# A hybrid layer with a mixture of experts on one core: order of the dense work, the gathering of token rows, and seven weight places

## The chip, the cores and the metric

The kernel runs on one core of a Trainium2 chip. A core has TensorE (matmuls into PSUM banks), VectorE, ScalarE, GpSimd (POOL) and SyncE (SP), which here issues the loads of the weights. The metric is device microseconds of one execution of the whole program.

## The reference

One layer over 320 tokens (256 of a prompt, 64 of a sample), D = 1024, in fp32: three branches out of one projection, mixed by gates, and then a mixture of experts.

```
xn = RMSNorm(x);  z = xn @ w_in            # 1024 x 10248
mLSTM: 4 heads of 256, causal conv over q and k, chunk scan, gates i and f
gMLP:  u * (w_s @ layernorm(gelu(gv)) + b_s), 4 groups of channels
memory attention: 4 heads over 256 memory tokens, mem @ w_mem_k, mem @ w_mem_v
x = x + (sum_b sigmoid(gate_b) * (branch_b @ w_br_b)) @ w_out
xf = RMSNorm(x)
group  = top 1 of 4   of xf @ w_router_group + b
expert = top 2 of the group's 8   of xf @ w_router_expert + b
x = x + sum over the two: p * ((silu(xf @ w_gate) * (xf @ w_up)) @ w_down)
y = RMSNorm(x);  further outputs: memory keys and values, mLSTM states, gv rows
```

There are 32 experts of 3 MB each (gate, up and down of 1024 x 256), all of which are read.

## The kernel before

Every product is made of fp32r parts. ScalarE copies a weight unit of 1 MB rounded to fp32r (the high part, L961 for dense units, L972 for expert units), VectorE subtracts that from the unit (the rest, L1331 and L1340), and TensorE sums three products of high and low parts. These two copies are called the split here. The activations are split in the same way.

The **dense half** has 63 units of 256 weight columns, which SP loads into a ring of two places. `make_steps` (L63 to L200) writes a list of steps; each engine walks the same list and does its own share of each step: TensorE the matmuls, ScalarE and VectorE what takes the sums out of PSUM and the small work. So a step's position in the list sets where its instructions stand in each engine's queue. Projections use a ring of four PSUM banks (`pj`), the small products one of four (`ms`), the transposes behind w_out three (`hx`). `early` holds the steps between the units of w_mem_k and w_mem_v; `gates` is one of them, and ScalarE makes the logarithm and exponential of the gate rows in it. The units of q and k (`qk`) have one attention event after each of 16 projections: transposed keys (`ka`), scores (`sc`), transposed probabilities (`pt`), the product with the values (`av`). On VectorE the convolution of a projection stands in the next `qk` step, and `behind_event` sets the split of a unit after that step's event. POOL copies the 64 sample tokens into `pair_v`, `pair_gv` and `pair_mix`, with which TensorE projects them; `pair_gv` is made in `heads_done`, after the outputs of the mLSTM states.

The w_out units add the residual (`res`), tile by tile of 128 tokens, and each unit brings transposes of normalised rows (`hnT`) and router products (`logits`) for two chunks of the unit before.

**Routing.** The 36 router columns are the stationary side (L595), so the logits lie as 36 rows by 320 tokens; ScalarE copies them and TensorE transposes them back (L791). VectorE finds the group with max and max_index, TensorE counts each token's place in its group (L795 to L800), and VectorE makes one-hot matrices `og` of 128 slots for each of the four groups (L1319). `gather` multiplies the split token rows `hn_h` and `hn_l` with them, 48 matmuls of 512 columns (L827), and ScalarE copies the result into `xg`, the tokens of all groups. `slot_weights` (L838) brings the experts' weights to the slots. If a group has more than 128 tokens, the whole is repeated in a loop. `keep_busy` (L572) issues matmuls without a use while TensorE would wait.

The **expert half** walks 32 experts: `gate_up` (L863), `hidden_T` (L873), `down` (L885), and after the eight experts of a group `scatter` (L902) adds the outputs to the token rows. Its 96 units of 1 MB go through six places (`NS`, `SLOT_AT`). The places are former buffers of the dense half, so `load_unit` (L500) waits, for each of the first loads, for the last reader of what stood there: the last place, for instance, for the gather,

```
                if u == NS - 1:
                    sp.wait_ge(m_gather, NQ * (lv + 1))
```

and every later load waits for the unit six before it to be used. SP issues the loads in this order.

## Time and profile before

| | |
|---|---|
| time, median of 3 runs | 910.92 us (907.49 to 911.32) |
| profiled execution | 915.64 us, span 913.8 us |
| TensorE, matmuls | 864.6 us busy, 95% of the span |
| TensorE, weight loads | 774.6 us |
| VectorE | 608.9 us, 67% |
| ScalarE | 488.3 us, 53% |
| POOL | 56.4 us |

The rows below are of this profiled execution, and their times count from the start of its span. Matmuls are pipelined, so a row of them may overlap the next a little. Idle time in brackets is that of the engine before the row, with the instruction that ended it.

### The profile page before, as it was taken

To read this page: it belongs to the slowest core of one execution; us is meant where nothing else is said; L and a number is where in the kernel's file an instruction comes from. 1 tells how busy PE (TensorE), PEld (TensorE's weight loads), DVE (VectorE), ACT (ScalarE), POOL (GpSimd) and SP (SyncE) were. 2 spreads that over 40 slices of the span, in tenths; PEclk is the share of its full clock that TensorE was granted. 3 is DMA by queue.
4 is the path that set the end of the run, shared out by engine and by line. 5 is a ranking of instruction groups with operands and counts; after the bars stand their busy time and mean duration, and the time that the engine had idled before them with its cause. 6 is when DMAs were issued, how large, how long until landed. Compare 5 with 4: busy or idle time off the path is not lost. (4 is left out here: it accounts for less than half of the span.)

```text
span 913.8 us, 12998 instructions
## 1 busy us (share of the span) xinstructions
PE 864.6 (95%) x5185; PEld 774.6 (85%) x5185; DVE 608.9 (67%) x827; ACT 488.3 (53%) x634; POOL 56.4 (6%) x118
## 2 busy tenths in 40 slices
PE   5989999989999998999999998999999999999994
PEld 5988989979988987999999997788777877887882
DVE  4565467763344256687655556768878988898875
ACT  5555466654423234453333343877677667677753
POOL 3302011120011011000000000000000000000000
PEclk9999999989999999999999999999999999999998
DMA  8846443324466857844446552149999999999961
GB/s 260 236 149 230 121 135 104 104 77 135 138 85 111 151 92 142 183 139 152 140 135 230 165 195 103 47 173 344 354 334 354 340 346 332 351 340 348 346 224 61
DMA packets 99236, 182.94 MB, mean 200 GB/s; under 512 B 5369, under 2 KB 71169, under 8 KB 99169
## 3 DMA queue, kind: packets, MB, share of 16 engines
q1 hardware_dynamic: 95264, 171.47, 59.5%
q0 software_dynamic: 3104, 8.39, 3.6%
q10 hardware_dynamic: 800, 2.18, 0.9%
q8 instruction: 44, 0.72, 0.4%
q14 instruction: 24, 0.19, 0.1%
HBM read 176.18 MB, written 5.82 MB: 199 GB/s over the span
## 5 line engine op out<-in xcount | busy, mean ns | idle before, releaser
L1331 DVE TENSOR_TENSOR unit_r<-arena,unit_r 128x2048 fp32r<-128x2048 f32 x63 | 144.5, 2293 | 173.1 <-ACT unit_r L961 173.1
L1340 DVE TENSOR_TENSOR w_r<-arena,w_r 128x2048 fp32r<-128x2048 f32 x96 | 218.8, 2288 | 41.1 <-ACT w_r L972 40.7
L566 PE MATMUL pj<-xn_r,unit_r 128*128 128x320 f32 x1536 | 235.3, 311 | 1.9 <-issue 1.6
L566 PEld LDWEIGHTS pj<-xn_r,unit_r 128*128 128x128 f32 x1536 | 225.6, 188 | 8.0 <-issue 5.5
L972 ACT ACTIVATE w_r<-arena 128x2048 fp32r<-128x2048 f32 x96 | 183.6, 1916 | 39.9 <-DMA arena<-in_w_exp_up 19.9
L863 PE MATMUL pj<-w_r,xg 128*128 128x512 f32 x768 | 191.0, 398 | 0.0
L863 PEld LDWEIGHTS pj<-w_r,xg 128*128 128x128 f32 x768 | 141.9, 189 | 30.6
L961 ACT ACTIVATE unit_r<-arena 128x2048 fp32r<-128x2048 f32 x63 | 120.3, 1909 | 36.3 <-DMA arena<-in_w_in 11.6
L885 PE MATMUL pj<-w_r,hidT 128*128 128x512 f32 x384 | 93.2, 391 | 3.5 <-DVE hidT L1695 1.9
L885 PEld LDWEIGHTS pj<-w_r,hidT 128*128 128x128 f32 x384 | 71.5, 188 | 20.9 <-DVE w_r L1340 4.5
L566 PE MATMUL pj<-br_r,unit_r 128*128 128x320 f32 x384 | 59.8, 311 | 1.7 <-issue 1.5
L566 PEld LDWEIGHTS pj<-br_r,unit_r 128*128 128x128 f32 x384 | 56.6, 188 | 3.3 <-issue 3.2
L634 PE MATMUL pj<-unit_r,mn_r 128*128 128x256 f32 x384 | 51.3, 295 | 7.0 <-DVE unit_r L1335 3.5
L634 PEld LDWEIGHTS pj<-unit_r,mn_r 128*128 128x128 f32 x384 | 49.5, 202 | 7.9 <-issue 6.6
L566 PE MATMUL pj<-unit_r,xn_r 128*128 128x256 f32 x384 | 49.1, 287 | 0.0
L566 PEld LDWEIGHTS pj<-unit_r,xn_r 128*128 128x128 f32 x384 | 47.6, 195 | 0.4 <-issue 0.3
L1215 ACT ACTIVATE hidT<-ms 128x256 fp32r<-128x256 f32 x32 | 12.3, 384 | 43.5 <-PE ms L873 43.4
L566 PE MATMUL pj<-u_r,unit_r 128*128 128x320 f32 x192 | 28.8, 309 | 0.0
L566 PEld LDWEIGHTS pj<-u_r,unit_r 128*128 128x128 f32 x192 | 28.3, 188 | 0.0
L1347 DVE SCALAR_TENSOR_TENSOR arena<-arena,prT 128x323 f32<-128x323 f32 x48 | 27.0, 562 | 1.7
L1109 ACT ACTIVATE arena<-pj 128x320 f32<-128x320 f32 x24 | 10.1, 430 | 29.8 <-PE pj L566 29.8
L652 PE MATMUL pj<-unit_r,mix_r 128*128 128x256 f32 x192 | 24.5, 284 | 0.0
(356 smaller groups left out, 839.8 us busy)
## 6 DMA issues: line engine op xcount, KB each, us to landing
arena<-in_w_in SPq DMA_DIRECT2D x40, 1024.0 KB, 5.4
arena<-in_w_exp_gate SPq DMA_DIRECT2D x64, 512.0 KB, 4.5
arena<-in_w_exp_up SPq DMA_DIRECT2D x64, 512.0 KB, 5.9
arena<-in_w_exp_down SPq DMA_DIRECT2D x64, 512.0 KB, 5.1
arena<-in_w_mem_k SPq DMA_DIRECT2D x4, 1024.0 KB, 7.1
arena<-in_w_mem_v SPq DMA_DIRECT2D x4, 1024.0 KB, 7.2
arena<-in_w_br_mem SPq DMA_DIRECT2D x4, 1024.0 KB, 5.0
arena<-in_w_br_mlstm SPq DMA_DIRECT2D x4, 1024.0 KB, 4.9
```

What stands on the lines that cost most here:

```text
L566: last = mm(bank_of(s)[0:out_rows, 0:out_cols], l, r, start=k == 0, stop=k == len(pairs) - 1)
L634: last = mm(b[:, 0:256], mn_r[:, p, k, a[1] * 128:a[1] * 128 + 128], w[:, q, k, :], start=k + m == 0, stop=k == KC - 1 and m == 2)
L652: last = mm(b[0:n, 0:256], mix_r[:, p, k, t0:t0 + n], w[:, q, k, :], start=k + m == 0, stop=k == KC - 1 and m == 2)
L863: last = mm(pj[:, x % 2, :].rearrange("p (h n) -> p h n", h=2), xg[:, k0 + k, xp, g * SLOTS:(g + 1) * SLOTS], w[:, wp, k, :, :], start=k0 ...
L885: last = mm(pj[:, 2 + half, :], hidT[:, x % 2, xp, c, :], w_r[u % NS][:, wp, c * D + half * 512:c * D + half * 512 + 512], start=e == 0 an ...
L961: af(unit_r[n % RING][:, 0, :], ringw[:, n % RING, :], ACT.Copy).then_inc(u_hi, 1)
L972: af(w_r[u % NS][:, 0, :], raw_w[u % NS], ACT.Copy).then_inc(m_hi, 1)
L1109: af(sg[:, k % 2, :], b[:, 0:T], ACT.Sigmoid).then_inc(free, 1)
L1215: af(hidT[:, x % 2, 0, :, :].rearrange("p a b -> p (a b)"), ms[:, x % 2, 0:DE], ACT.Copy).then_inc(m_hth, 1)
L1331: v.tensor_tensor(unit_r[n % RING][:, 1, :], ringw[:, n % RING, :], unit_r[n % RING][:, 0, :], ALU.subtract).then_inc(u_lo, 1)
L1340: v.tensor_tensor(w_r[u % NS][:, 1, :], raw_w[u % NS], w_r[u % NS][:, 0, :], ALU.subtract).then_inc(m_lo, 1)
L1347: ins = v.scalar_tensor_tensor(o, r[:, j:j + CONVW], prT[:, P_CW + 16 * j + c:P_CW + 16 * j + c + 1], o, ALU.mult, ALU.add)
```

## The change

- `gates` is cut in two: the logarithm and exponential become a step `gates_log` one place later.
- Convolution, probabilities and the split of a unit become steps of their own (`conv`, `probs`, `unit_split`) and stand behind each attention event.
- In the w_out units the transposes and router products stand one tile later, and the variance is a step `moe_var`.
- The router products are three matmuls of 36 columns for each chunk, straight into token rows; copy and transposes back go. The group is found by comparison with the maximum and a weighted row of numbers instead of max_index.
- The gather matmuls, the split of the token rows and their zero fills go. SP writes the normalised token rows to memory (`x_rows`) in three pieces. TensorE multiplies token numbers with the one-hots (`slot_tokens`), VectorE copies the numbers, and POOL gathers 128 rows of each group by an indirect DMA into `xrow`, where the token rows stood. Eight transposes for each group (`slot_rows_T`), ScalarE's rounded copy and VectorE's rest bring them into one of two places `xg`. Group 0 comes before the experts, after 14 fill matmuls; groups 1 to 3 after experts 5, 9 and 17. `slot_weights` stands after the first `gate_up`.
- Seven places for expert units: the seventh is where part of the gathered tokens stood; place 5 now waits for the last dense split, place 6 for the last router product, and each later load for the unit seven before it.
- On POOL `pair_gv` stands after the outputs of the third head.

The core of the diff:

```diff
-NS = 6
+NS = 7
...
-NQ = 2 * KC
+ROWS_AT = {5: 1, 9: 2, 17: 3}
...
-             xT(0), xT(1), xT(2), lambda: None, lambda: step("gates"), x_rest(0), x_rest(1), x_rest(2),
+             xT(0), xT(1), xT(2), lambda: None, lambda: step("gates"), lambda: (step("gates_log", ring=None, eng=None), x_rest(0)()), x_rest(1), x_rest(2),
...
+            if c:
+                step("conv", c - 1, ring=None, eng=None)
+            if f is sc:
+                step("probs", h, 0, ring=None, eng=None)
+                step("probs", h, 1, ring=None, eng=None)
+            if c % 2:
+                step("unit_split", n, ring=None, eng=None)
...
-            if u and j < 2:
+            if u and j >= 1:
                 for c in (2 * u - 2, 2 * u - 1):
-                    if j == 0:
+                    if j == 1:
...
+    step("moe_var", ring=None, eng=None)
...
-        SLOT_AT = (BR0, XN0, Q0, Q0 + 2 * UW, SP0 + 2 * UW, RING0)
+        SLOT_AT = (BR0, XN0, Q0, Q0 + 2 * UW, SP0 + 2 * UW, RING0, B0 + 2 * UW)
...
-        xg = rounded("xg", B0, KC, 2, G * SLOTS)
+        xrow = at(XS, 3, D)
+        xg = [rounded(f"xg{k}", B0 + k * 2 * KC * SLOTS, KC, 2, SLOTS) for k in range(2)]
...
+                        for j, i in enumerate(RES_ORDER[3]):
+                            t0, n = TILES[i]
+                            sp.wait_ge(s_xs, 3 + 9 + j + 1)
+                            sp.dma_start(x_rows[t0:t0 + n, :], xs_tm[0:n, i, :]).then_inc(s_rows, 16)
                         sp.wait_ge(ready["pj"], NPJ)
+                    elif u == 5:
+                        sp.wait_ge(u_lo, len(UNITS))
+                    elif u == 6:
+                        sp.wait_ge(s_logits, 1)
...
-                    last = mm(ms[:, 3, 0:T], wrow[:, c * (G + E):c * (G + E) + 128], hnT[:, c, :], start=c == 0, stop=c == KC - 1)
+                    for i, (t0, n) in enumerate(TILES):
+                        last = mm(ms[0:n, 3, i * 64:i * 64 + G + E], hnT[:, c, t0:t0 + n], wr[:, c, :], start=c + i == 0, stop=c == KC - 1, skip_group_check=True)
                     if c == KC - 1:
                         last.then_inc(s_logits, 1)
+                        keep_busy(8)
...
-                elif kind == "lgt":
-                    pe.wait_ge(s_lgT, 1)
-                    for i, (t0, n) in enumerate(TILES):
-                        last = tr(b[0:n, i * 128:i * 128 + 128], lgT[:, t0:t0 + n], ident[:, :])
...
-                for q in range(NQ):
-                    c, part = q % KC, q // KC
-                    if q == KC:
-                        pe.wait_ge(s_hnl, 3 * lv + 6)
-                    if q >= 4:
-                        pe.wait_ge(m_xg, NQ * lv + q - 3)
+                    pe.wait_ge(s_tokid, 1)
+                for g in range(G):
+                    pe.wait_ge(m_onehot, G * lv + g + 1)
+                    b = pj[:, 0, :] if g else ms[:, 3, :]
                     for i in range(3):
-                        if q == 0:
-                            pe.wait_ge(m_onehot, 3 * lv + i + 1)
-                        last = mm(gather_banks[q % 4], hn_r[part][:, i, c, :], og[:, i, :, :].rearrange("p g s -> p (g s)"), start=i == 0, stop=i == 2)
-                    last.then_inc(m_gather, 1)
+                        last = mm(b[:, 2 * g:2 * g + 2], og[:, i, g, :], tokid[:, i, :], start=i == 0, stop=i == 2)
+                    if g in (0, G - 1):
+                        last.then_inc(m_slot, 1)
+
+            def slot_rows_T(lv, g):
+
+                if g == 0:
+                    until(pe, m_yl, 2 * G * lv)
+                elif g == 1:
+                    pe.wait_ge(m_ohT, G * lv + G)
+                elif g == 3:
+                    pe.wait_ge(m_add, 6 * G * lv + 6)
+                pe.wait_ge(m_row[g], 16 * lv + 16)
+                banks = pj if g == 0 else ms
+                cols_of = xrow[:, g % 3, :].rearrange("s (p k) -> s k p", k=KC)
+                for half in range(2):
+                    for k in range(4):
+                        last = tr(banks[:, 2 + half, k * 128:(k + 1) * 128], cols_of[:, 4 * half + k, :], ident[:, :])
+                    last.then_inc(m_rowT, 1)
...
-                if x == 0:
-                    pe.wait_ge(m_xg, NQ * lv + (NQ - 4 if part == "A" else NQ))
+                if x % EPG == 0:
+                    pe.wait_ge(m_xgl, 2 * (G * lv + g) + (1 if part == "A" else 2))
...
+                    if g < 2:
+                        pe.wait_ge(m_xgl, 2 * (G * lv + g + 2) + 2)
...
-                gather(lv)
-                slot_weights(lv)
+                slot_tokens(lv)
+                if isinstance(lv, int):
+                    keep_busy(14)
+                slot_rows_T(lv, 0)
                 for x in range(E):
                     g, e = x // EPG, x % EPG
                     gate_up(lv, x, "A")
+                    if x == 0:
+                        slot_weights(lv)
...
+                    if x in ROWS_AT:
+                        slot_rows_T(lv, ROWS_AT[x])
...
-                elif kind == "gates":
+                elif kind == "gates_log":
...
-                        hn_high(i, 0, 96)
...
+            def slot_x_high(lv, g):
+                if g >= 2:
+                    act.wait_ge(m_used, NU * lv + AT[EPG * (g - 1) - 1, "B"] + 1)
+                banks = pj if g == 0 else ms
+                for half in range(2):
+                    act.wait_ge(m_rowT, 2 * (G * lv + g) + half + 1)
+                    af(xg[g % 2][:, 4 * half:4 * half + 4, 0, :], banks[:, 2 + half, :].rearrange("p (k s) -> p k s", s=SLOTS), ACT.Copy).then_inc(m_xgh, 1)
...
-            def hn_rest(i, p0, p1, value):
-                n = TILES[i][1]
-                dve.wait_ge(s_hnh, value)
-                v.tensor_tensor(hn_l[0:n, i, :, p0:p1], xs_tm[0:n, i, KC * p0:KC * p1].rearrange("t (p k) -> t k p", k=KC), hn_h[0:n, i, :, p0:p1],
-                                ALU.subtract).then_inc(s_hnl, 1)
+            def token_onehots(g0, g1):
+
+                for g in range(g0, g1):
+                    v.tensor_tensor(og[:, :, g, :], slotno[:, :].unsqueeze(1).to_broadcast([128, 3, SLOTS]),
+                                    key[:, :, g:g + 1].to_broadcast([128, 3, SLOTS]), ALU.is_equal).then_inc(m_onehot, 1)
+
+            def slot_index(lv, k):
+
+                dve.wait_ge(m_slot, 2 * lv + k + 1)
+                if k == 0:
+                    v.tensor_copy(slot_token[:, 0:1], ms[:, 3, 0:1]).then_inc(m_index, 1)
+                else:
+                    v.tensor_copy(slot_token[:, 1:G], pj[:, 0, 0:2 * G].rearrange("p (g a) -> p g a", a=2)[:, 1:G, 0]).then_inc(m_index, 1)
+
+            def slot_x_rest(lv, g):
+                banks = pj if g == 0 else ms
+                for half in range(2):
+                    dve.wait_ge(m_xgh, 2 * (G * lv + g) + half + 1)
+                    x_ = xg[g % 2][:, 4 * half:4 * half + 4, :, :]
+                    v.tensor_tensor(x_[:, :, 1, :], banks[:, 2 + half, :].rearrange("p (k s) -> p k s", s=SLOTS), x_[:, :, 0, :], ALU.subtract).then_inc(m_xgl, 1)
...
-                if unit_due(kind, a) is not None:
-                    unit_second_part(unit_due(kind, a))
...
-                elif kind == "qk" and a[0] >= 1:
-                    conv(a[0] - 1)
+                elif kind == "conv":
+                    conv(a[0])
...
+                    link(v.tensor_reduce(gmax[:, :, 0:1], lg[:, :, 0:G], axis=AX.X, op=ALU.max))
+                    link(v.tensor_tensor(cand[:, :, 0:G], lg[:, :, 0:G], gmax[:, :, 0:1].to_broadcast([128, 3, G]), ALU.is_equal))
+                    dve.wait_ge(s_const, 2)
+                    link(v.tensor_tensor(cand[:, :, 0:G], cand[:, :, 0:G], iog[:, :, :], ALU.mult))
+                    link(v.tensor_reduce(first, cand, axis=AX.X, op=ALU.max))
+                    v.tensor_tensor(ohg, cand[:, :, 0:G], first.to_broadcast([128, 3, G]), ALU.is_equal).then_inc(s_route, 1)
+                elif kind == "ranks":
+                    ins = v.scalar_tensor_tensor(key, b[:, 0:3 * G].rearrange("p (i g) -> p i g", g=G), 1.0, ohg, ALU.add, ALU.mult)
                     ins.then_inc(free, 1)
-                    dve.wait_ge(*done("lgt"))
-                    link(v.tensor_copy(group8[:, :, 0:G], lg[:, :, 0:G]))
-
-                    for i in range(3):
-                        ins = v.max(gmax[:, i, :], group8[:, i, :])
-                    link(ins)
-                    for i in range(3):
-                        ins = v.max_index(gidx[:, i, :], gmax[:, i, :], group8[:, i, :])
-                    link(ins)
-                    link(v.tensor_copy(gid, gidx[:, :, 0:1]))
-                    dve.wait_ge(s_const, 2)
-                    v.tensor_tensor(ohg, iog[:, :, :], gid.to_broadcast([128, 3, G]), ALU.is_equal).then_inc(s_route, 1)
+                    dve.wait_ge(*done("ranks"))
+                    token_onehots(0, 2)
+                    slot_index(0, 0)
+                    token_onehots(2, G)
...
+                    slot_index(0, 1)
...
-                elif kind == "heads_done":
-                    pool.wait_ge(*done("num", 3, 2))
-                    pair_samples(pair_gv, xn_r)
...
+                    elif seq == 1 and h == 2:
+                        pool.wait_ge(*done("kt", 2, 1))
+                        pool.wait_ge(*done("ss", 2))
+                        pair_samples(pair_gv, xn_r)
...
+            def gather_rows(lv):
+
+                for k in range(G):
+                    if k < 2:
+                        pool.wait_ge(m_index, 2 * lv + k + 1)
+                    elif k == 3:
+                        pool.wait_ge(m_rowT, 2 * G * lv + 2)
+                    pool.indirect_dma_start(xrow[:, k % 3, :], None, x_rows, bass.IndirectOffsetOnAxis(slot_token[:, k:k + 1], 0)).then_inc(m_row[k], 16)
```

The first piece of order is ScalarE's queue where the gate rows are made, in the second unit of w_mem_v; L1044 (after: L1050) copies a projection, L1026 and L1027 (after: L1032 and L1033) are the exponential and the logarithm, L961 (after: L973) is the high part of the next unit. Before:

```order
L1044 ACTIVATE arena<-pj,rs 128x256
L1026 ACT_TABLE_LOAD
L1026 ACTIVATE arena<-arena 4x320
L1027 ACT_TABLE_LOAD
L1027 ACTIVATE arena<-arena 4x320
L1044 ACTIVATE arena<-pj,rs 128x256
L961 ACTIVATE unit_r_53<-arena 128x2048
```

After:

```order
L1050 ACTIVATE arena<-pj,rs 128x256 x2
L973 ACTIVATE unit_r_53<-arena 128x2048
L1032 ACT_TABLE_LOAD
L1032 ACTIVATE arena<-arena 4x320
L1033 ACT_TABLE_LOAD
L1033 ACTIVATE arena<-arena 4x320
L1050 ACTIVATE arena<-pj,rs 128x256 x2
```

The two functions and their table loads now stand behind the copy and the split that stood behind them.

The second piece is VectorE's queue at the last head of the attention. Ahead of both stands the maximum of the first row of scores (`nmx<-ms 128x2`); the exponentials and their sums `sume` come from ScalarE. L1344 and L1347 (after: L1351 and L1354) are the convolution, L1335 (after: L1342) is the rest of the product of the head before, L1331 (after: L1338) the rest of a unit. Before:

```order
L1449 RECIPROCAL rse<-sume 128x2
L1451 TENSOR_SCALAR arena<-arena,rse 128x256 x2
L1446 TENSOR_REDUCE nmx<-ms 64x1
L1449 RECIPROCAL rse<-sume 64x1
L1451 TENSOR_SCALAR arena<-arena,rse 64x256
L1344 COPY arena<-stT 128x3
L1347 SCALAR_TENSOR_TENSOR arena<-arena,prT 128x323 x3
L1335 TENSOR_TENSOR br_r<-ms,br_r 128x2x256
L1335 TENSOR_TENSOR br_r<-ms,br_r 128x2x64
L1331 TENSOR_TENSOR unit_r_53<-arena,unit_r_53 128x2048
L1344 COPY arena<-stT 128x3
L1347 SCALAR_TENSOR_TENSOR arena<-arena,prT 128x323 x3
```

After:

```order
L1451 TENSOR_REDUCE nmx<-ms 64x1
L1351 COPY arena<-stT 128x3
L1354 SCALAR_TENSOR_TENSOR arena<-arena,prT 128x323 x3
L1457 RECIPROCAL rse<-sume 128x2
L1459 TENSOR_SCALAR arena<-arena,rse 128x256 x2
L1457 RECIPROCAL rse<-sume 64x1
L1459 TENSOR_SCALAR arena<-arena,rse 64x256
L1342 TENSOR_TENSOR br_r<-ms,br_r 128x2x256
L1342 TENSOR_TENSOR br_r<-ms,br_r 128x2x64
L1351 COPY arena<-stT 128x3
L1354 SCALAR_TENSOR_TENSOR arena<-arena,prT 128x323 x3
L1338 TENSOR_TENSOR unit_r_53<-arena,unit_r_53 128x2048
```

The second maximum stands ahead of the first reciprocal, one convolution stands between them, and the other has changed places with the split; behind each piece comes the copy of the transposed probabilities (L1458, after: L1466).

The third piece is POOL's queue at its end, with the outputs of the last head's states. Before:

```order
L1877 DMA out_mlstm_C_prompt<-arena 128x2x256
L1878 DMA out_mlstm_n_prompt<-arena 128x2x1
L1877 DMA out_mlstm_C_sample<-arena 128x2x256
L1878 DMA out_mlstm_n_sample<-arena 128x2x1
L1796 COPY pair_gv<-xn_r 128x8x64 x2
L1888 DMA out_gmlp_v_sample<-arena 64x1024
L1796 COPY pair_mix<-mix_r 128x8x64 x2
L1883 MEMSET hn_h 64x1024
L1885 MEMSET hn_l 64x1024
```

After:

```order
L1805 COPY pair_gv<-xn_r 128x8x64 x2
L1883 DMA out_mlstm_C_prompt<-arena 128x2x256
L1884 DMA out_mlstm_n_prompt<-arena 128x2x1
L1883 DMA out_mlstm_C_sample<-arena 128x2x256
L1884 DMA out_mlstm_n_sample<-arena 128x2x1
L1893 DMA out_gmlp_v_sample<-arena 64x1024
L1805 COPY pair_mix<-mix_r 128x8x64 x2
L1902 DMA arena<-x_rows,slot_token 128x1024 x4
```

`pair_gv` stands ahead of the four output DMAs, the zero fills of `hn_h` and `hn_l` are gone, and four indirect DMAs (L1902) stand at the end.

## Rows read from the trace of the kernel before

**Rows 1.** the page's 40 slices: granted clock in tenths, GB/s of all loads
```profile
PEclk9999999989999999999999999999999999999998
GB/s 260 236 149 230 121 135 104 104 77 135 138 85 111 151 92 142 183 139 152 140 135 230 165 195 103 47 173 344 354 334 354 340 346 332 351 340 348 346 224 61
```

**Rows 2.** stretches: us, PE, PEld, DVE, ACT, POOL, PEclk, DMA, GB/s
```profile
175.00:200.00 25.00, 21.01 (x119) 19.34 (x118) 15.71 (x31) 13.95 (x34) 2.46 (x8) 0.86 0.27 85
604.32:897.40 293.08, 285.62 (x1266) 229.11 (x1265) 245.62 (x181) 200.84 (x166) 0.00 (x0) 1.00 0.92 325
```

**Rows 3.** timeline, gate rows: start, us, what, count, [idle before <- releaser]
```profile
47.90 9.02 PE L634 MATMUL pj<-unit_r,mn_r 128*128 128x256 f32 x72
...
59.57 10.35 PE L634 MATMUL pj<-unit_r,mn_r 128*128 128x256 f32 x72 [2.65 <-DVE unit_r L1331]
```

**Rows 4.** timeline, the last head of the attention
```profile
178.88 2.73 PE L726 MATMUL ms<-arena 128*128 128x256 f32 x16
...
182.66 0.47 ACT L1054 ACTIVATE arena<-ms,nmx 64x256 f32<-64x256 f32 x1 [1.26 <-issue]
...
186.83 0.89 DVE L1335 TENSOR_TENSOR br_r<-ms,br_r 128x512 fp32r<-128x512 f32 x2 [1.19 <-ACT br_r L1060]
...
191.14 1.74 DVE L1347 SCALAR_TENSOR_TENSOR arena<-arena,prT 128x323 f32<-128x323 f32 x3
...
193.58 5.35 PE L726 MATMUL ms<-arena 128*128 128x256 f32 x16 [3.99 <-DVE arena L1458]
```

**Rows 5.** timeline, the first gv unit
```profile
357.68 0.73 POOL L1877 DMA_DIRECT2D out_mlstm_C_prompt<-arena  x1 [24.13 <-ACT arena L1103]
...
361.69 1.17 POOL L1796 CAST pair_gv<-xn_r 128x512 fp32r<-128x512 f32 x2
...
363.01 3.28 PE L580 MATMUL pj<-unit_r,pair_gv 128*128 128x256 f32 x16 [4.03 <-POOL pair_gv L1796]
...
373.02 2.15 PE L580 MATMUL pj<-unit_r,pair_gv 128*128 128x256 f32 x16
```

**Rows 6.** TensorE's waits, 520 to 605 us: us in total, times, longest
```profile
PE ms L595 <- ACT arena L1180: 2.3, 2, 1.6
PE ms L787 <- DVE arena L1596: 2.0, 2, 1.5
```

**Rows 7.** timeline, routing and gathering
```profile
582.79 1.43 PE L595 MATMUL ms<-arena,wrow 128*128 128x320 f32 x4
...
585.47 0.57 DVE L1618 SCALAR_TENSOR_TENSOR arena<-ms,rs,wrb 128x36 f32<-128x36 f32 x3 [0.31 <-PE ms L791]
...
587.58 0.40 DVE L1635 TENSOR_TENSOR arena<-arena 128x32 f32<-128x32 f32 x3
...
588.98 1.90 DVE L1319 TENSOR_TENSOR og<-slotno,arena 128x512 fp32r<-128x512 f32 x3
...
589.02 1.14 PE L572 MATMUL pj<-ident 128*128 128x128 f32 x8
...
594.15 0.14 DVE L1652 TENSOR_REDUCE cnt<-ms 1x1 f32<-1x4 f32 x1
...
599.02 4.49 DVE L1340 TENSOR_TENSOR w_r<-arena,w_r 128x2048 fp32r<-128x2048 f32 x2
...
601.72 2.74 PE L838 MATMUL ms<-pone_r,og 128*128 128x10 f32 x24
...
604.32 8.65 PE L863 MATMUL pj<-w_r,xg 128*128 128x512 f32 x36
```

**Rows 8.** DMA issues: count, KB each, median us from issue to landing
```profile
arena<-in_cache_mem_v POOLq DMA_DIRECT2D x4, 256.0 KB, 3.7
...
arena<-in_state_mlstm_C POOLq DMA_DIRECT2D x4, 256.0 KB, 11.0
```

**Rows 9.** groups, 604.3 to 897.4 us: count | busy, mean ns | idle before
```profile
L972 ACT ACTIVATE w_r<-arena 128x2048 fp32r<-128x2048 f32 x92 | 176.1, 1917 | 39.9 <-DMA arena<-in_w_exp_up 19.9 <-DMA arena<-in_w_exp_down 19.5
...
L1702 DVE TENSOR_TENSOR yo<-pj,yo 128x512 fp32r<-128x512 f32 x6 | 3.8, 675 | 0.0
```

162 lines of the change are left out of this document (66 added, 96 removed).

## The prediction

> **What bounds the kernel now.** I read the busy table by slices first, then TensorE's waits, then the stretches around each wait, because TensorE is the engine that is nearly always busy. It works 864.6 of 913.8 us, so time can only come from its idle time, from stretches at the lower clock, or from work taken off it. [Rows 1] show the clock at full speed nearly everywhere and the loads at about 345 GB/s from 630 to 880 us. The kernel has two halves: a dense half up to about 581 us, in which weights arrive at 80 to 230 GB/s and TensorE is the bound, and an expert half from 604.32 to 897.4 us, in which TensorE (busy 285.62 of 293.08 us) and the loads are nearly level [rows 2]. Between them lie some 23 us of routing and gathering. Three waits of 2.65 to 4.03 us and a few smaller ones are all that TensorE loses in the dense half that this change can reach [rows 3 to 6].
>
> All sums are made against the profiled execution: span 913.8 us, 915.64 us in all, which is 4.7 us above the median of the timed runs (910.92 us). I take the same microseconds off both.
>
> **Part A, gate logarithms one step later.** ScalarE loads two tables for the gate rows before it copies the next projection and splits the next unit (first piece of order); VectorE's half of the split follows, and the next 72 matmuls wait for it 2.65 us [rows 3]. They then take 10.35 us; the 72 before took 9.02 us. This is the lower clock after the wait, 1.33 us. After the change the split follows the copy at once: the 24 matmuls that free the place end at 47.90 + 9.02/3 = 50.9; copy about 0.5; split 1.9 [rows 9]; VectorE 2.25 (half of 4.49 [rows 7]): 55.6 us, 1.3 us before the matmuls arrive at 56.92. The tables now lie behind the split and before two copies that nobody waits for at once; the next split would end about 62 us, 0.8 us ahead of its use. Gain 4.0 us; bounds 0 (that margin goes) and 4.0.
>
> **Part B, convolution and split behind the attention event.** At the last head TensorE waits 3.99 us for VectorE's copy of the transposed probabilities, since a split and a convolution (1.74 us for its three steps, 1.9 with the copy) stand ahead of it; then the 16 matmuls take 5.35 us where the same 16 took 2.73 us before [rows 4]. The stretch 175 to 200 us has a mean clock of 0.86 [rows 2]: here too the engine came back at the lower level. Before, ScalarE's exponential of the second row of scores stood 1.26 us waiting for its maximum, which VectorE found only after the first row, and so ScalarE's copy of the previous head's product, and VectorE's rest of it, came at 186.83 [rows 4]. The second piece of order shows both maxima first, then a convolution that covers the exponentials, and the next convolution ahead of the split, which has to wait for ScalarE, instead of behind it. So the product moves to 185.6; with its 0.9, a convolution of 1.9, the split of 2.25 and half a copy of 0.9 TensorE is released at 191.1, where it arrives at 193.58 - 3.99 = 189.6: 1.5 us of the wait stay, and if the same lead of 1.2 us at the head before lasts, nearly nothing. I take 1.3 us left and the clock full: 3.99 + 2.62 - 1.3 = 5.3, bounds 1 and 6.6.
>
> **Part C, sample pairs of gv earlier on POOL.** The pair copies stand behind the last head's four output DMAs, before which POOL idled 24.13 us; they start at 361.69 and hold TensorE 4.03 us; its 16 matmuls then take 3.28 us and later ones 2.15 us [rows 5]. In the third piece of order they stand ahead of those DMAs, about 24 us earlier, so the whole is gone: 4.03 + 1.13 = 5.2 us. Late next are the scaled heads, which VectorE finishes faster when POOL isn't copying beside it. Taken 5.0, bounds 3 and 5.2.
>
> **Part D, transposes and logits one place later.** In the w_out units TensorE waits 2.3 us for ScalarE's copy and 2.0 us for VectorE's product [rows 6], 0.5 us of it in the part below. One more group of matmuls, about 3 us, now lies before each: 3.8 us gained. Against it stand router products of 36 columns, six for a pair of chunks where there were two of 320. One such can cost no more than a fill of 128 columns, 0.28 us (8 half matmuls in 1.14), so a pair costs at most 1.7 instead of 1.43 us [rows 7]: 0.9 us for three pairs; and one odd transpose is copied only after a split, about 0.4 us. Gain 2.5, bounds 0 and 3.8. The token rows' own split (hn) leaves ScalarE and VectorE here as well; nothing on TensorE waited for it.
>
> **Part E, from the last logits to the first expert matmul.** Before, the logits end at 582.79 + 1.43 = 584.2; copied, transposed and back they reach VectorE at 585.47, token one-hots start at 588.98, and 48 gather matmuls and the slot weights put the first expert matmul at 604.32 [rows 7]. After: the copy and the transposes go (1.15 us), the index search becomes five ops of about 0.2 us (0.5 us less), the last logits cost 0.15 more: one-hots at 587.5. TensorE's three products for the slot numbers stand behind the fill matmuls, which end 1.5 us earlier than 590.16, thus 588.7; products 0.3, index copy 0.2: POOL issues the gather at 589.2. No row shows an indirect DMA. POOL's plain loads of 256 KB landed in 3.7 us, and in 11.0 us when much was queued [rows 8]. Here 512 KB come while 3 MB of weights and the 1.3 MB written to memory are still in the queues. I take 5.5 us, nearer the quick row, since the three places before it have had 7 us: landed at 594.7 (592.9 to 600.2). Four transposes at 0.15, a copy and a subtraction of 0.68 each [rows 9] and hand-overs: 2.2 us, 596.9. VectorE's own queue is later: index copy to 589.2, two one-hots of three quarters of 0.63 us, masked logits 1.4 (587.58 to 588.98 before), index copies 0.2, then the counting and weighting that runs from 594.15 to 599.02 before (4.9 us) ends at 596.7; subtraction: 597.4. Matmuls from 598.0. Gain 6.3, bounds 1.9 (landing at 600.2) and 7.3. For such a DMA only the Trainium skill has a price: "DMA: Bandwidth & Descriptors", section "Anatomy of one DMA — SWDGE (gpsimd) path", gives about 2 us and the bytes at 436 GB/s, by which 512 KB would land in an estimated 3.2 us; the sum would stay, as VectorE's queue ends later.
>
> **Part F, the expert half.** The slot weights (2.74 us) now lie behind the first group, and three times eight transposes come in, 0.14 us each by the fills, 3.4: plus 6.1 us. Against it stand 7.46 us of idle [rows 2]. It comes from loads: ScalarE's splits waited 39.9 us for them [rows 9]. Before, 91 MB (95.4e6 bytes) start only when the gather has ended; at 345 GB/s that takes 277 us of TensorE's 293. After, seven places are full when the half begins, and 89 MB take 270 us of some 293. A place is refilled 3 us earlier than needed before. I leave 2 us of the idle time: minus 5.5. VectorE gets 6 x 0.68 = 4.1 us more on some 246 of 293. Sum plus 0.6, bounds minus 1.3 (no idle) and plus 10 (idle stays, VectorE's extra work lands on the path).
>
> **Sum.** -4.0 - 5.3 - 5.0 - 2.5 - 6.3 + 0.6 = -22.5 us: 893.1 for a profiled execution, 888.4 us for the median. The tail after 897.4 is as before.
>
> **Rivals.**
> 1. *The gather lands late.* For it: four loads, weights and a write share the queues; against: the quick row. At 11.0 us E is 1.9 and the time 892.8.
> 2. *The clock falls in the gather wait.* The 14 fills last about 4 us (28 halves at 0.14) from 590.4, the copies after the transposes leave about 1 us; if the rows land later than that, TensorE stands still. After stands of 2.65 to 4.03 us it worked at the lower clock [rows 3 to 5], at a price of up to 2.6 us: 891.0; with a late landing 895.4. The Trainium skill's rule bears on this rival ("TensorE: Matmul & The Clock Gate", "Part 1: The HAM clock gate"): the throttled state is the default, and only activity releases it; by it no part of the fills could be spared, by the rows the fills reach to the landing and nothing is paid.
> 3. *Waits come back elsewhere in the dense half*: the next split or copy is late where the old one was. Half of A to D stays: 888.4 + 8.4 = 896.8.
> 4. *Seven places don't help.* The write of the rows and the gathers take 3.4 MB, 10 us of the loads' time, just when the places fill, and VectorE is the bound in the steps with a gathered group: F plus 8 instead of 0.6, 895.8.
> 5. *Slower.* POOL builds the gather row by row. If each of 128 rows cost what a whole DMA costs it to issue (0.73 us [rows 5]), the first group would land at 589.2 + 93 = 682 and the first matmuls come 87 us after 598: 975 us. It decides from 27.1 us on (the gain of 22.5 and 0.5%), that is from a landing at 622, or 0.26 us a row. Against it: POOL's loads of 256 KB, 256 pieces of 1 KB, land in 3.7 us [rows 8].
>
> **How the numbers follow.** Forecast 0.55; rival 1 0.14, 2 0.10, 3 0.11, 4 0.07, 5 0.03. A measurement tells a difference of 0.5%, 4.6 us here, so faster begins at 906.3. The forecast and rivals 1 to 4 are faster, except where two or three of them meet (0.04, about the same). So faster 0.93, same 0.04, slower 0.03. The forecast's own range by its bounds is 882 to 894. The upper end of the range takes rivals 2 to 4 and some of their sum, 899; the lower end is all terms at their best (4.0 + 6.6 + 5.2 + 3.8 + 7.3 + 1.3 = 28.2: 882.7) and 2 us for what the clock gives back beyond, 880.
>
> **What would show it.** In the changed profile: no wait of TensorE over 1.5 us at the third w_mem_v unit, at the last attention product and at the first gv samples, and clock 1.0 there; the first expert matmul about 23.1 us earlier than 604.32 (A to E; 581.2), 16 to 18 us after the last residual matmul instead of 23; TensorE idle under 3 us in the expert half; its length 293.7. The forecast is wrong if the gather's landing, and not VectorE's subtraction, ends last by more than 3 us, if a new wait of several us stands in the dense half, or if ScalarE still waits some 40 us for expert weights and TensorE with it.

## The result, and the profile after

| | before | changed |
|---|---|---|
| median of 10 runs each | 908.18 us (902.97 to 911.32) | 900.31 us (897.55 to 904.12) |
| ratio | | 0.9925, 95% interval 0.9904 to 0.9946 |
| profiled execution, span | 915.64 us, 913.8 | 901.0 us, 899.2 |

The changed kernel is faster by about 8 us; 22.5 were forecast, and 900.31 us lies above the range. The profiles are 14.6 us apart, and even that flatters the change: the profiled execution of before was 7.5 us over its own median.

The granted clock of the changed kernel in 40 slices of its page:

```profile
PEclk9999999999999999999999998789999999999997
```

The slices show no dip in the first half any more [rows 1], but a new one at slices 25 to 27, where the residual stage, the router and the gather are.

The three places of A to C in the timeline of the changed kernel (start, us, engine, line, operation, count, in brackets the idle time before and what ended it):

```profile
48.11 17.67 PE L636 MATMUL pj<-unit_r,mn_r 128*128 128x256 f32 x144
...
184.93 2.73 PE L728 MATMUL ms<-arena 128*128 128x256 f32 x16
...
345.33 2.08 PE L581 MATMUL pj<-unit_r,pair_gv 128*128 128x256 f32 x16
...
376.51 1.86 PE L567 MATMUL pj<-xn_r,unit_r 128*128 128x320 f32 x10 [3.19 <-DVE unit_r L1338]
```

The waits of [rows 3 to 5] are gone: 144 matmuls in one piece, 2.73 us for the attention product (5.35 before), no wait at the pairs of gv. But 31 us behind the pairs stands a new wait of 3.19 us for a split. The residual stage begins at 524.3 us, 14.4 earlier than before, where A to C said 14.3. That this agrees is mostly luck: against a second profile of the kernel before (k11, below) it is 8.0 us earlier, 6.0 of it from B. Behind it the forecast failed openly. The residual stage in the same timeline:

```profile
541.58 1.89 ACT L984 ACTIVATE w_r<-arena 128x2048 fp32r<-128x2048 f32 x1
...
543.78 0.42 ACT L1181 ACTIVATE arena<-ms 128x320 f32<-128x320 f32 x1
...
544.34 0.84 PE L596 MATMUL ms<-wr,arena 128*128 128x36 f32 x6 [3.45 <-ACT arena L1181]
...
546.25 1.43 PE L596 MATMUL ms<-wr,arena 128*128 128x36 f32 x6 [1.07 <-DVE arena L1611]
...
547.61 7.90 PE L654 MATMUL pj<-unit_r,mix_r 128*128 128x256 f32 x48
```

ScalarE splits an expert unit (L984) ahead of the transposes' copy (L1181) for which TensorE waits; the 48 residual matmuls behind take 7.90 us, where such 48 take 5.85 at the full clock. The two waits sum to 4.5 us, as much as TensorE waited in this stage before (2.3, 2.0 and 0.2). The last router product ends 49.3 us after the first residual matmul; before it was 45.5.

Routing and gathering, TensorE, VectorE and POOL:

```profile
571.51 2.13 PE L596 MATMUL ms<-wr,arena 128*128 128x36 f32 x12
573.57 3.78 PE L573 MATMUL pj<-ident 128*128 128x128 f32 x16
...
578.46 0.17 DVE L1638 SCALAR_TENSOR_TENSOR arena<-ms,arena 128x12 f32<-128x12 f32 x1 [3.09 <-PE ms L795]
...
582.09 0.16 DVE L1324 CAST slot_token<-ms 128x1 uint32<-128x1 f32 x1 [2.39 <-PE ms L814]
...
583.12 1.05 POOL L1902 DMA_INDIRECT arena<-x_rows,slot_token  x1 [55.31 <-DVE slot_token L1324]
...
584.07 5.96 PE L573 MATMUL pj<-ident 128*128 128x128 f32 x28
...
591.88 3.06 PE L867 MATMUL pj<-w_r,xg 128*128 128x512 f32 x12 [0.97 <-DVE xg L1333]
```

and the stretches (us, busy time of TensorE, its weight loads, VectorE, ScalarE, POOL, then granted clock, DMA share, GB/s):

```profile
570.00:575.00 5.00, 5.00 (x28) 4.19 (x28) 2.65 (x14) 4.20 (x5) 0.00 (x0) 0.74 0.87 276
575.00:580.00 5.00, 5.00 (x26) 5.00 (x25) 1.54 (x5) 1.33 (x2) 0.00 (x0) 0.50 0.97 365
580.00:585.00 5.00, 4.92 (x24) 4.84 (x24) 2.74 (x17) 0.21 (x1) 1.19 (x2) 0.50 0.25 98
585.00:590.00 5.00, 5.00 (x28) 5.00 (x27) 4.06 (x30) 0.00 (x0) 1.76 (x2) 0.55 0.77 252
591.88:882.58 290.70, 289.12 (x1312) 235.16 (x1312) 252.25 (x190) 198.98 (x173) 0.24 (x1) 1.00 0.90 324
```

TensorE is busy (4.92 to 5.00 of each 5 us) and at 1.2 GHz from 572 to 589 us. At that clock its fills last 3.78 and 5.96 us, and VectorE stands 3.09 and 2.39 us for rank and slot sums that are queued behind the first fills. The first expert matmul comes 18.2 us after the last router product (20.1 before, 13.7 forecast). The expert half takes 290.70 us with 1.58 idle (293.08 with 7.46 [rows 2]); ScalarE's splits wait 0.5 us for loads instead of 39.9 [rows 9]:

```profile
L984 ACT ACTIVATE w_r<-arena 128x2048 fp32r<-128x2048 f32 x92 | 172.6, 1910 | 0.5 <-DMA arena<-in_w_exp_up 0.5
```

### The profile page after: what moved, and what is told of

The parts are those of the page before. It is cut to its first block and busy times, and to the rows that moved or that the text cites. A ratio compares the mean times of both kernels' runs of the same rounds, so it can differ in the third digit from the quotient of the medians.

```text
span 899.2 us, 13097 instructions
## 1 busy us (share of the span) xinstructions
PE 865.4 (96%) x5234; PEld 783.0 (87%) x5234; DVE 604.8 (67%) x827; ACT 470.5 (52%) x619; POOL 55.6 (6%) x120
## 2 busy tenths in 40 slices
DMA packets 100179, 186.35 MB, mean 207 GB/s; under 512 B 5480, under 2 KB 71280, under 8 KB 100112
## 5 line engine op out<-in xcount | busy, mean ns | idle before, releaser
L1338 DVE TENSOR_TENSOR unit_r<-arena,unit_r 128x2048 fp32r<-128x2048 f32 x63 | 145.1, 2303 | 162.6 <-ACT unit_r L973 162.5
L1347 DVE TENSOR_TENSOR w_r<-arena,w_r 128x2048 fp32r<-128x2048 f32 x96 | 216.7, 2285 | 32.9 <-ACT w_r L984 32.8
L984 ACT ACTIVATE w_r<-arena 128x2048 fp32r<-128x2048 f32 x96 | 180.1, 1909 | 0.5 <-DMA arena<-in_w_exp_up 0.5
L973 ACT ACTIVATE unit_r<-arena 128x2048 fp32r<-128x2048 f32 x63 | 120.1, 1907 | 35.9 <-DMA arena<-in_w_in 14.8
L1354 DVE SCALAR_TENSOR_TENSOR arena<-arena,prT 128x323 f32<-128x323 f32 x48 | 26.9, 561 | 1.7
```

The costliest lines, as they stand in the source:

```text
L973: af(unit_r[n % RING][:, 0, :], ringw[:, n % RING, :], ACT.Copy).then_inc(u_hi, 1)
L984: af(w_r[u % NS][:, 0, :], raw_w[u % NS], ACT.Copy).then_inc(m_hi, 1)
L1338: v.tensor_tensor(unit_r[n % RING][:, 1, :], ringw[:, n % RING, :], unit_r[n % RING][:, 0, :], ALU.subtract).then_inc(u_lo, 1)
L1347: v.tensor_tensor(w_r[u % NS][:, 1, :], raw_w[u % NS], w_r[u % NS][:, 0, :], ALU.subtract).then_inc(m_lo, 1)
L1354: ins = v.scalar_tensor_tensor(o, r[:, j:j + CONVW], prT[:, P_CW + 16 * j + c:P_CW + 16 * j + c + 1], o, ALU.mult, ALU.add)
```

## The experiments

The second number is the ratio to the kernel before, run on the same chip (median there 910.6 to 911.4), with its interval. The changed kernel wasn't run again on these chips: its 900.31 us stand beside a kernel before of 908.18, some 3 us less than theirs. So times are compared with it by the ratios (0.9925 for the changed kernel).

**Later split (k1).** 898.98 us, 0.9857 (0.9818 to 0.9897).

```diff
-                    if k in (1, 4):
+                    if k in (1, 5):
                         unit_high(0, k // 4)
...
-                    elif (u, i) == (1, 1):
+                    elif (u, i) == (1, 2):
                         unit_rest(0, 1)
```

> The changed kernel, but ScalarE and VectorE split the second expert unit one residual tile later (behind the copies of the first two transposed chunks instead of ahead of them). My theory: this split stands ahead of the copies for which TensorE waits 3.45 and 1.07 us in the changed kernel, and the clock that falls there costs another 2 us: both waits under 1 us, the clock 1.0 from 540 to 560 us, the first expert matmul 4 to 7 us earlier than 591.9, the time some 895 us where the changed kernel has 900.3. Rival (the residual sums themselves come too late from VectorE, because everything before them is 14 us earlier): the same wait stands there with another releaser, time within 2 us of 900.

From its timeline:

```profile
339.57 1.91 ACT L973 ACTIVATE unit_r<-arena 128x2048 fp32r<-128x2048 f32 x1 [11.52 <-DMA arena<-in_w_in]
...
345.48 2.08 PE L768 MATMUL ms<-arena 128*128 128x257 f32 x4 [6.92 <-DVE arena L1505]
...
549.27 2.20 PE L596 MATMUL ms<-wr,arena 128*128 128x36 f32 x12 [2.04 <-ACT arena L1181]
551.40 8.36 PE L654 MATMUL pj<-unit_r,mix_r 128*128 128x256 f32 x48
```

The waits shrink from 3.45 and 1.07 to one of 2.04 us, and the stage to the last router product from 49.3 to 46.8: the split was the greater part. It is still not shorter than the 45.5 of before: one wait stays, since a dense split of 2.29 us stands ahead of the sums on VectorE, and the clock still fell at 550 us, so that the 48 residual matmuls took 8.36 us; it fell again in the routing. The ratio is 0.7% below the changed kernel's, 6 us, which fits the 4 to 7 us of the theory; the 895 was missed only as an absolute time. The profiled execution, the slowest of the six (902.28), shows less, because gv began at 349.5 instead of 339.5 us: ScalarE's split waited 11.52 us there for a load of w_in, and a scaled head that stands behind it in VectorE's queue (L1505) held TensorE 6.92 us.

**Wide router products (k2).** 901.8 us, 0.9893 (0.9852 to 0.9934).

```diff
-                        last = mm(ms[0:n, 3, i * 64:i * 64 + G + E], hnT[:, c, t0:t0 + n], wr[:, c, :], ...)
+                        last = mm(ms[0:n, 3, i * 128:i * 128 + 128], hnT[:, c, t0:t0 + n], wrow[:, c * (G + E):c * (G + E) + 128], ...)
```

> The changed kernel, but each router product goes over 128 columns instead of 36 (the other 92 are not used). My theory: the clock falls at about 571 us because TensorE does almost nothing but narrow products from 568.9 us on; with wide ones the granted clock stays 1.0 up to the first expert, the 16 and 28 fills take 2.3 and 4.0 us instead of 3.8 and 6.0, the slot numbers come 3 to 4 us earlier, the first expert matmul comes 16 us or less after the last router product (18.3 in the changed kernel), time about 897. Rival (it falls because TensorE stood 4.5 us at 541 to 546 us, or because of the waits of routing itself): the clock is 0.5 from 575 to 585 as before, and the wider products cost up to 1 us: 900 to 901.

Its timeline from the last router product on, and the stretches:

```profile
578.47 2.08 PE L599 MATMUL ms<-wrow,arena 128*128 128x128 f32 x12
580.48 2.05 PE L575 MATMUL pj<-ident 128*128 128x128 f32 x16
...
586.66 3.37 PE L575 MATMUL pj<-ident 128*128 128x128 f32 x28
590.42 1.16 PE L834 MATMUL pj<-ident,arena 128*128 128x128 f32 x8 [0.40 <-DMA arena<-x_rows,slot_token]
593.26 3.06 PE L870 MATMUL pj<-w_r,xg 128*128 128x512 f32 x12 [1.68 <-DVE xg L1336]
596.15 2.86 PE L845 MATMUL ms<-pone_r,og 128*128 128x10 f32 x24
598.87 7.27 PE L870 MATMUL pj<-w_r,xg 128*128 128x512 f32 x24
```

```profile
580.00:585.00 5.00, 5.00 (x44) 4.66 (x42) 2.62 (x11) 3.29 (x3) 0.00 (x0) 1.00 1.01 355
585.00:590.00 5.00, 4.62 (x39) 4.31 (x38) 4.46 (x32) 0.22 (x1) 2.81 (x3) 1.00 0.94 332
```

The clock stays at 1.00 to the first expert, the fills last 2.05 and 3.37 us, and that expert comes 12.7 us after the last router product. So the fall goes with the narrow products: in all six profiles with 36 columns it comes between the last 24 of them and the first expert, for 3.4 to 17 us; of the four with 128, three have none there, and k5 has one of 3.4 us, behind the products for the slot numbers. Here the clock falls later, behind the wait of 1.68 us and the slot weights of 10 columns (24 matmuls in 7.27 us, 5.83 at full clock). The theory's 897 was missed, and a timed gain can't be told from none (the intervals of 0.9893 and 0.9925 overlap); in the profiled execution gv began late again (348.6 us), and whether the others did isn't shown.

**Fewer fills (k3).** 901.62 us, 0.9894 (0.9848 to 0.994).

```diff
-                        keep_busy(8)
...
-                    keep_busy(4)
```

> The changed kernel without the 8 fill matmuls behind the last router product and without the 4 behind the group totals; the 14 ahead of the first transposes stay. My theory: at the lower clock these 24 half matmuls, 5.8 us, stand in TensorE's queue ahead of the rank products and of the slot numbers, for which VectorE waited 3.09 and 2.39 us: without them the slot numbers come 4 to 5 us earlier and the first expert matmul 3 to 4 us earlier, although the clock stays low: time about 897. Rival (the fills are what brings the clock back before the experts): the clock is still 0.5 in the first 10 us of the expert half and the first experts lose 3 us or more: 900 to 903.

The first expert comes 14.8 us after the last router product, 3.5 earlier than in the changed kernel, with the clock at 0.50 for 10 us and at 1.00 again when the experts begin. So those fills cost 3 to 4 us in the queue and didn't keep the clock. The 897 was missed; the timed gain (0.9894) lies within the noise.

**Dense edits alone (k4).** 901.95 us, 0.9911 (0.988 to 0.9943): the kernel before with parts A, B and C.

```diff
+             xT(0), xT(1), xT(2), lambda: None, lambda: step("gates"), lambda: (step("gates_log", ring=None, eng=None), x_rest(0)()), x_rest(1), x_rest(2),
...
+                step("conv", c - 1, ring=None, eng=None)
...
+                step("probs", h, 0, ring=None, eng=None)
...
+                step("unit_split", n, ring=None, eng=None)
...
+                    elif seq == 1 and h == 2:
...
+                        pair_samples(pair_gv, xn_r)
```

> The kernel before with only the three dense edits: the gate logarithms one step later, convolution, probabilities and split behind the attention event, and the sample pairs of gv earlier on POOL. In the profiles the changed kernel is 14.4 us ahead when the residual stage begins. My theory: these three edits give nearly the whole gain, and the router, the gather and the places give about nothing in sum: 14 us less than the kernel before if its profiled execution is like its timed ones, and 8 us less, about 900, if that execution was a slow one by 7 us. Rival (the router, the gather and the seven places carry half of it): 904.

They give all that the changed kernel gives; router, gather and seven places add nothing measurable in sum.

**Both repairs and six fills (k5).** 896.84 us, 0.986 (0.9813 to 0.9906): the edits of k1 and k2, and

```diff
                 slot_rows_T(lv, 0)
+                if isinstance(lv, int):
+                    keep_busy(6)
```

> The changed kernel with router products over 128 columns, the second expert unit split one residual tile later, and 6 more fills behind the transposes of the first gathered rows. With the products alone the first expert matmul came 62.9 us after the start of the residual stage and the clock fell at 597 us, behind a wait of 1.68 us; with the split alone 62.6; the changed kernel has 67.6. My theory: the two repairs add up and the fills hold the clock: 58 to 59 us, clock 1.0 from 575 to 610 us, expert half 296.5 us as in the changed kernel; time 891 to 894. Rival (the landing of the gathered rows, about 6 us behind its issue, now ends last, or the fall at 550 us stays and costs the rest): 61 to 62 us, time 896 or more.

From the first residual matmul to the first expert it takes 60.0 us (67.6 in the changed kernel). The repairs add up, 1 to 2 us short of 58 to 59; the clock fell at 547 and 581 us, 3.4 us each, against the theory. The time missed the 891 to 894.

**Pairs of gv back (k6).** 902.58 us, 0.9912 (0.9884 to 0.9941); part C undone.

```diff
-                    elif seq == 1 and h == 2:
...
-                        pair_samples(pair_gv, xn_r)
...
+                elif kind == "heads_done":
...
+                    pair_samples(pair_gv, xn_r)
```

> The changed kernel with the sample pairs of gv made where they were before, behind the outputs of the last head. My theory: the stage from 240 to 380 us is bound by the loads of w_in, which land there in 14 us and in 5.3 elsewhere, and what part C gained at 361.69 is lost again in waits for late units: TensorE waits some 4 us for the pairs, but less for units behind them; the time stays within 2 us of 900.3. Rival (part C as predicted, 5.2 us of the path): 905.

```profile
350.69 3.75 PE L581 MATMUL pj<-unit_r,pair_gv 128*128 128x256 f32 x16 [3.22 <-POOL pair_gv L1805]
```

TensorE waits 3.2 us for the pairs again, but the stretch from the v units to the residual is 339.5 us: within the 336.9 to 343.3 of seven profiles with the pairs early (mean 340.6). Part C gave nothing that can be measured.

**Six places (k7).** 907.43 us, 0.9968 (0.9938 to 0.9998).

```diff
-NS = 7
+NS = 6
```

> The changed kernel with six places for expert units instead of seven (the last of them, as place 5 of seven, waits for the last dense split). My theory (part F): the seventh place and the early start of the loads took out 5.5 of 7.5 us of idle time; with six, loads still start early, so that about half of it comes back: expert half 299 us instead of 296.5, time 903. First rival (the places carry all): 302 us, time 906. Second rival (only the early start counts): no difference, 900.

From the first expert matmul to TensorE's last one it takes 302.9 us instead of 296.5, the first rival's number, and ScalarE's splits wait for loads again:

```profile
L984 ACT ACTIVATE w_r<-arena 128x2048 fp32r<-128x2048 f32 x92 | 175.8, 1916 | 38.3 <-DMA arena<-in_w_exp_up 23.4 <-DMA arena<-in_w_exp_down 14.5
```

The place carries 6.4 us of the expert half, and some 4 us by the ratios. In this profile the first expert came 14.0 us after the last router product, with the same narrow products and fills that have 18.2 in the changed kernel; the clock was low there for 3.4 us instead of 17.

**Without the vectors n (k8).** 889.0 us, 0.9785 (0.9742 to 0.9827).

```diff
-                    pool.dma_start(n[0, 0, h]..., src[:, :, HD:HD + 1], allow_slow_non_contiguous=True).then_inc(out, 16)
```

> The changed kernel without the outputs of the mLSTM vectors n (four heads, prompt and sample, 256 pieces of 4 bytes each), which are left out. My theory: these pieces hold up the loads of w_in between 240 and 380 us: without them a load lands in 5 to 6 us as elsewhere, not 14, TensorE's waits for unit splits there are gone (3 to 10 us in the profiles of the changed kernel and its variants), and the time falls by 3 to 7 us to 893 to 897. Rival (the 256 KB of C in and out, or the memory where the weights stand, slow the loads): they still take 12 us or more, and the time stays at 900.

The waits of ScalarE and VectorE for these outputs go with them. DMA issues from 240 to 340 us, of the kernel before, of the changed kernel and then of this one (count, KB each, median us to landing):

```profile
arena<-in_w_in SPq DMA_DIRECT2D x6, 1024.0 KB, 14.2
```

```profile
arena<-in_w_in SPq DMA_DIRECT2D x6, 1024.0 KB, 14.0
arena<-in_w_br_mem SPq DMA_DIRECT2D x4, 1024.0 KB, 5.1
```

```profile
arena<-in_w_in SPq DMA_DIRECT2D x7, 1024.0 KB, 5.3
arena<-in_w_br_mem SPq DMA_DIRECT2D x4, 1024.0 KB, 5.3
arena<-in_state_mlstm_C POOLq DMA_DIRECT2D x2, 256.0 KB, 4.0
```

The theory holds beyond its numbers: the loads land in 5.3 us, the stretch from the v units to the residual falls to 330.2 us, TensorE waits 0.4 us in it, and 11 us are gained.

**n as rows (k9).** 889.14 us, 0.9747 (0.9713 to 0.9781). It beats both kernels.

```diff
+                    g.tensor_copy(cvo[:, 0, 8 * seq + 2 * h:8 * seq + 2 * h + 2], src[:, :, HD]).then_inc(s_ncopy[seq], 1)
...
+                    last = tr(b[0:16, 0:128], cvo[:, 0, 0:16], ident[:, :])
...
+                        pool.dma_start(O[name][0, 0].rearrange("h (k p) -> (h k) p", p=128), cvs[8 * seq:8 * seq + 8, 0, :]).then_inc(s_nout, 16)
```

> The kernel with wide products, later split and six more fills (k5), in which the mLSTM vectors n go out as 16 rows of 128 values: POOL copies them beside each other, TensorE transposes them once after the units of u, and two DMAs write them, instead of 16 DMAs of 256 pieces of 4 bytes. Without these outputs the stage from the v units to the residual took 330.2 us instead of 337 to 343. My theory: the same here, w_in loads of 5.3 us between 240 and 380 us, 11 us less than k5's 896.8: 885 to 888. Rival (only the missing work of the output, not its small pieces, made that gain): 894 or more.

The stretch is 330.3 us and the first expert 12.7 us behind the last router product. The 885 to 888 were missed by 1 us; by the ratios (0.9747 and 0.9860) it is 10 us less than k5, near the 11 of the theory, and the rival's 894 is refuted. The clock falls at the slot weights, as in k2, for 3.4 us. The outputs are eight DMAs in the kernels with pieces, not 16, and the two that replace them are issued at 402 us, behind the stretch: k9 changes the size of the pieces and their place together, and doesn't tell the two apart.

**Residual stage in the old order (k10).** 889.2 us, 0.9762 (0.9731 to 0.9793).

```diff
-            if u and j >= 1:
+            if u and j < 2:
...
-                    if j == 1:
+                    if j == 0:
```

> As k9, but with the transposes and router products of the residual stage where the kernel before has them, and the second expert split where both kernels have it. The kernel with the dense edits alone has 45.5 us from the first residual matmul to the last router product, the later place with the later split 46.9, the changed kernel 49.3. My theory: the later place (part D) is worth less than nothing: 1 to 2 us less than k9. Rival (part D as predicted): 2 to 3 us more than k9.

No difference from k9: the place of part D is worth nothing either way, once the split doesn't stand in front. TensorE waits 3.9 us in this stage at the full clock, in k9 2.0 us with 6.8 us at the lower clock, and both take 48 us to the last router product.

**The kernel before again (k11).** One execution of 908.68 us.

> The kernel before, unchanged, for a second profile. Its profiled execution of 915.64 us lies 5 us above the median of its 23 timed runs (910.6). My theory: the waits of parts A and B are set by the order of instructions and stand in every execution (v units start at 198.7 us), and what varies is the stage from the v units to the residual (340.0 us in the first profile) by the loads of w_in. Rival (the waits of A and B vary): the v units start 3 us or more earlier or later.

Its timeline at the places of A, B and C:

```profile
57.31 8.87 PE L634 MATMUL pj<-unit_r,mn_r 128*128 128x256 f32 x72 [0.29 <-DVE unit_r L1331]
...
189.83 4.32 PE L726 MATMUL ms<-arena 128*128 128x256 f32 x16 [3.99 <-DVE arena L1458]
...
358.17 2.14 PE L580 MATMUL pj<-unit_r,pair_gv 128*128 128x256 f32 x16
```

The wait of 2.65 us at the gates is 0.29, that of 4.03 at gv is not there; the 3.99 of part B stands as it was. So both theories were half right. In place of the wait at gv TensorE waits 3.6 us for a split at 312 us, and the stage is 338.4 us long (340.0 in the first profile). ScalarE's split of the unit before the gates, in the first profile and in this one:

```profile
46.54 1.91 ACT L961 ACTIVATE unit_r<-arena 128x2048 fp32r<-128x2048 f32 x1 [3.28 <-DMA arena<-in_w_mem_v]
```

```profile
43.99 1.91 ACT L961 ACTIVATE unit_r<-arena 128x2048 fp32r<-128x2048 f32 x1 [0.56 <-DMA arena<-in_w_mem_v]
```

In the first execution one load of w_mem_v came 2.55 us late, and the gates made that visible on TensorE.

## Why the prediction was wrong

The stages by TensorE's first matmul of each (us): from the start to the w_in units; from there to the v units; to the first residual matmul; to the first expert matmul; from there to TensorE's last matmul.

| | to w_in | to v | to residual | to expert | to the end |
|---|---|---|---|---|---|
| before, first profile | 73.7 | 125.0 | 340.0 | 65.6 | 298.9 |
| before, second profile | 70.0 | 123.9 | 338.4 | 65.6 | 298.0 |
| changed | 69.6 | 117.9 | 336.9 | 67.6 | 296.5 |
| six other profiles with its dense half (k1 to k5, k7) | 69.5 to 70.1 | 117.9 | 338.5 to 343.3 | 60.0 to 65.6 | 296.2 to 302.9 |
| k9 | 69.4 | 117.9 | 330.3 | 61.2 | 297.9 |

Against the second profile (908.68 us, near the median of ten) the changed one gains 7.6 us up to TensorE's last matmul; the medians of ten differ by 7.9. The parts below are measured against it.

- **A (-4.0):** measured -0.4. The failed step is the premise that the 2.65 us wait belongs to the order. The row was read rightly, but it was the mark of a late load in one of two executions; the order alone costs 0.29. The bound of 0 was named for another reason.
- **B (-5.3):** measured -6.0, the one large term that held. The wait of 3.99 us is in both profiles, its releaser is an engine behind its own queue and no load, and it is gone in all profiles with the new order. Of the 1.3 us that I left standing nothing stayed.
- **C (-5.0):** not measurable, as k6 shows; the stage is 1.6 us shorter, less than it varies. The failed step is "the whole is gone": it is true of this wait, but not of the time. The loads of w_in land in 14 us there, and TensorE waits for a late split instead (3.19 us in the changed kernel), or for a scaled head queued behind one (6.92 in k1). Rival 3 says this, with half of A to D, and the prediction names "a new wait of several us" in the dense half as a sign of being wrong; the place was these loads, which I hadn't priced, though the kernel before has them too (14.2 us for six loads issued from 240 to 340 us).
- **D (-2.5):** measured +3.8 to the last router product. "One more group of matmuls now lies before each" left out that an expert split on ScalarE and VectorE lies there too, 1.89 and 2.29 us, ahead of the copies. k1 shows it. So the 3.8 us of waits that were to go came back in full (4.5 us in either kernel), and behind them TensorE ran at the lower clock for 6.8 us; it was busy 44.9 us in the stage instead of 41.0. The order of ScalarE's queue, which I had read at the gates only, would have told it.
- **E (-6.3):** measured -1.9. The step that failed is "fill matmuls, which end 1.5 us earlier": I costed the router products of 36 columns and the fills behind them at the full clock. At the lower one the fills ended 2 us after VectorE's group choice, and the slot numbers came 8.5 us after the last router product instead of 4.9. With wide products (k2) they came after 4.6, the rows 4.2 us behind the issue (5.5 taken), and the first expert after 12.7 (13.7 forecast): the chain was right, the clock was not. Rival 2 had the fall in the gather's wait, after the fills; it came before them, with nothing waiting. The rule that I drew from the Trainium skill ("TensorE: Matmul & The Clock Gate", "Part 1: The HAM clock gate"), that only activity releases the throttled state, didn't help to place it, and the trace doesn't bear it out here: by the row, TensorE was busy 5.00 of 5.00 us at clock 0.50. What I concluded from it, that no fill could be spared, k3 contradicts for the 12 fills ahead of the gather; the 14 in the gather's wait weren't tested.
- **F (+0.6):** measured -2.4 against the first profile, -1.5 against the second, both below the lower bound. The idle fell to 1.58 us (2 taken) and the loads' wait went, as forecast; the term that was mis-sized is the added work, which cost 3.5 us of TensorE instead of 6.1. k7 confirms the place: 6.4 us. Rival 4 is refuted.
- **Rivals 1 and 5:** the landing was quick, 4.2 us in k2; rival 5 is refuted by it.
- **The base** was 910.92, the median of three; ten gave 908.18, and about 911 on the two chips of the experiments.
- **In sum**, by the stages, -0.4 - 6.0 - 1.6 + 3.8 - 1.9 - 1.5 = -7.6 us, where -22.5 were forecast: A, C, D and E failed, and B alone carries most of what is left.

What stays open: why the clock falls at the slot weights in k2, k7, k9 and k10 and not in the changed kernel, why the fall behind the narrow products lasts 3.4 us in k7 and 17 in the changed kernel, and whether the fall at 550 us is due to the wait alone.

## What to carry to other kernels

A wait in one profile is a price of the code only if its releaser is a queue, and taking it out gains time only if nothing else in the stage, such as late loads, then holds the engine (part C); where a load stands behind the wait, look at a second profile, or at how long the same load takes elsewhere, before it is entered as a gain. Ask of each step that is moved what else of those engines stands at its new place, splits and loads for another part of the program included. And when wide matmuls are exchanged for narrow ones, look for what the clock does to everything queued behind them, fills above all.

## What the runs showed of the hardware

- Eight outputs of 1 KB in pieces of 4 bytes slowed other transfers far more than their size tells. Without them the page counts 256 packets fewer (99,923 instead of 100,179), and 1 MB loads fall from 14.0 to 5.3 us, loads of C from 17.9 to 4.0. From 240 to 380 us the DMA engines are busy 0.68 of the time at 130 GB/s in the changed kernel and 0.43 at 138 in k9, which writes n as rows later. What about these outputs does it, the 4 bytes or their writes in this stretch, is not shown; but it is the loads' own packets that take longer: queue, packets, MB and share of the 16 engines' time in this stretch, changed kernel and k8:

```profile
q1 hardware_dynamic: 14237, 14.37, 54.5%
```

```profile
q1 hardware_dynamic: 15356, 15.50, 35.6%
```

- The Trainium skill ("DMA: Bandwidth & Descriptors", "Why small descriptors are slow (HBM only)") names a fixed cost of about three cycles a packet and 32 bytes of descriptor data. By that, an estimate, even 2048 pieces of three cycles are 384 cycles on each of the 16 engines for all eight outputs. The measured effect on the loads is some 9 us each, which 384 cycles would reach only at 23 ns a cycle; the measurement decides.
- TensorE ran at 1.2 GHz for 17 us while busy 4.92 to 5.00 of each 5 us, from the last 12 of 24 router products of 36 columns on, with six transposes of 64 rows among them. With 128 columns in place of 36 it stayed at 2.4 GHz up to the first expert in the same order of work in k2 and k9; in k5 it fell once, for 3.4 us.
